# The second mixer of a two-layer decoder step: columns of the input projection reordered, cached key and value groups placed behind other tiles

**Profile.** The page is one execution under the profiler, slowest core; times in us unless marked ns, Lnnn a source line. Parts: engine busy times, 40 slices in busy tenths (PEclk is TensorE's granted clock), DMA queues, the critical chain, the costliest instruction groups (busy, mean ns, idle before and its releaser), DMA issues.

```text
span 1337.0 us, 28496 instructions
## 1 busy us (share of the span) xinstructions
PE 1309.9 (98%) x11612; PEld 1242.0 (93%) x11612; DVE 784.6 (59%) x1011; ACT 452.2 (34%) x600; POOL 545.0 (41%) x245
## 2 busy tenths in 40 slices
PE   9999999999999999999999988899999999999997
PEld 8999999999999999999999963489999999999996
DVE  2465768787655553223888968757787554440045
ACT  3521243443332232222424235554443323321123
POOL 3434333466655564334200020013465565564353
PEclk9999999999999999999999989999999999999998
DMA  7222232233333232222699989942233222332211
GB/s 261 92 70 74 79 93 72 69 111 82 97 97 94 83 122 87 96 86 64 231 357 317 310 292 404 396 157 82 79 95 94 82 91 94 94 114 87 87 44 64
DMA packets 84572, 180.53 MB, mean 135 GB/s; under 512 B 25993, under 2 KB 26122, under 8 KB 83986
## 3 DMA queue, kind: packets, MB, share of 16 engines
q1 hardware_dynamic: 83810, 175.57, 40.1%
q0 software_dynamic: 688, 3.92, 0.9%
HBM read 173.40 MB, written 6.05 MB: 134 GB/s over the span
## 4 chain that ended last, share of the span: by engine, by line
PE 92%; SPq 3%; DMA 2%; DVE 2%; issue 1%; ACT 0%; ACTq 0%; DVEq 0%
PE ps L1119 83%; SPq L385 2%; PE ps L1540 2%; DMA pages<-in_cache_v 1%; PE ps L1275 1%; PE ps L1637 1%; DMA x<-in_xt 0%; PE ps L1241 0%; PE ps L1511 0%; PE ps L1418 0%; DVE pj L2595 0%; PE ps L1658 0%; SPq L375 0%; PE ps L1624 0%; PE ps L1331 0%
## 5 line engine op out<-in xcount | busy, mean ns | idle before, releaser
L934 POOL TENSOR_TENSOR wl<-raw,wh 128x1024 fp32r<-128x1024 f32 (+1 forms) x163 | 451.6, 2771 | 499.9 <-ACT wh L446 494.3
L1119 PE MATMUL ps<-xh,wh 128*128 128x260 f32 x2112 | 433.5, 286 | 1.8 <-DVE xl L1927 1.4
L1119 PE MATMUL ps<-xl,wh 128*128 128x260 f32 x2112 | 428.0, 284 | 0.0
L1119 PE MATMUL ps<-xh,wl 128*128 128x260 f32 x2112 | 426.6, 284 | 0.0
L446 ACT ACTIVATE wh<-raw 128x1024 fp32r<-128x1024 f32 (+1 forms) x178 | 198.9, 1117 | 526.1 <-PE ps L1119 526.0
L1119 PEld LDWEIGHTS ps<-xh,wh 128*128 128x128 f32 x2112 | 329.4, 189 | 8.5 <-issue 5.0
L1119 PEld LDWEIGHTS ps<-xl,wh 128*128 128x128 f32 x2112 | 328.8, 189 | 0.0
L1119 PEld LDWEIGHTS ps<-xh,wl 128*128 128x128 f32 x2112 | 327.5, 189 | 0.0
L1119 PE MATMUL ps<-hh,wh 128*128 128x260 f32 x704 | 142.1, 283 | 0.0
L1119 PE MATMUL ps<-hh,wl 128*128 128x260 f32 x704 | 141.5, 282 | 0.0
L1119 PE MATMUL ps<-hl,wh 128*128 128x260 f32 x704 | 141.3, 282 | 0.0
(11 more groups left out here) (364 smaller groups left out, 1449.5 us busy)
## 6 DMA issues: line engine op xcount, KB each, us to landing
raw<-in_w_f_in SPq DMA_DIRECT2D x88, 512.0 KB, 3.6
pages<-in_cache_kt SPq DMA_DIRECT2D x128, 256.0 KB, 4.3
pages<-in_cache_v SPq DMA_DIRECT2D x128, 256.0 KB, 4.7
raw<-in_w_f_out SPq DMA_DIRECT2D x32, 704.0 KB, 4.1
raw<-in_w_ab_in SPq DMA_DIRECT2D x23, 512.0 KB, 3.6
raw<-in_w_cd_in SPq DMA_DIRECT2D x20, 512.0 KB, 5.2
raw<-in_w_ab_out SPq DMA_DIRECT2D x8, 512.0 KB, 3.5
raw<-in_w_cd_out SPq DMA_DIRECT2D x8, 512.0 KB, 6.4
```

Of the source, the lines that this page charges most:

```text
L934: nc.gpsimd.tensor_tensor(wl[:, j % SPLIT, 0:b * P], raw[:, j, 0:b * P], wh[:, j % SPLIT, 0:b * P].bitcast(F32), ALU.subtract).then_inc(w_ ...
L1119: mm = nc.tensor.matmul(out[h], w[:, slot, block_at * P:block_at * P + P], rows[k][:, HT * h:end if h else HT], start=start and a, stop=st ...
```

**Old kernel.**

| what | before |
| --- | --- |
| median of 3 runs | 1341.85 us (1339.4 to 1341.97) |
| the profiled execution's own time | 1338.81 us |
| its span in the trace | 1337.0 us |
| TensorE busy | 1309.9 us (98%) |
| VectorE / ScalarE / GpSimd busy | 784.6 / 452.2 / 545.0 us |
| read from memory | 173.40 MB |

**Computes.**

```python
def _mixer_cd(x, past, conv_prev, p):
    w_in, b_f, conv_w, conv_b, ln_g, ln_b, w_out = p
    ...
    q, k, v, f, a, gate = _split(x @ w_in, CD_SPLITS)
    q, k, v = hs(q), hs(k), hs(v)
    logf = jax.nn.log_sigmoid((f + b_f).astype(F32))
    if past is None:
        o_c = _fox_prompt(q, k, v, logf)
    else:
        o_c = _fox_sample(q, k, v, logf, *past)
    u = a * jax.nn.sigmoid(gate)
    y_d, conv_state = _causal_dwconv(u, conv_prev, conv_w)
    y_d = jax.nn.silu(_layernorm(y_d + conv_b, ln_g, ln_b))
    out = jnp.concatenate([o_c.reshape(b_, l_, -1), y_d], axis=-1) @ w_out

def _fox_sample(q, k, v, lf, k_past, v_past, lf_past):
    ...
    s_past = _fox_logits(q, k_past, c_new, c_past, qi, jnp.arange(p_len))
    s_new = _fox_logits(q, k, c_new, c_new, qi, qi)
    p = jax.nn.softmax(jnp.concatenate([s_past, s_new], axis=-1), axis=-1).astype(v.dtype)
    return (jnp.einsum('bhqk,bkhd->bqhd', p[..., :p_len], v_past)
            + jnp.einsum('bhqk,bkhd->bqhd', p[..., p_len:], v))
```

**Modification.** The projection's columns are put in the order queries, first half of gate and partner, keys, second half of gate and partner, values. The key groups go in threes and twos: four inside tile 5 (before its last two blocks), then 1, 3, 3, 2, 3, 3, 2, 3, 3, 2, 3 behind tiles 5 to 15. Eleven value groups go behind tiles 16 to 19 (3, 3, 2, 3), two stand ahead of the steps, and 19 lie within the first 13 steps (1, 1, 1, 3 in turn). The SyncE queue issues pages and weights in an order to match. The first half of the maxima is found in tiles 14 to 15 instead of 16 to 18, the second half behind tiles 17 to 19 instead of in steps 0 to 1; the queries, the taps, the staging of probabilities and the sample tokens' output are moved along, the last into step 14. The number of matmuls, bytes and taps stays the same.

```diff
@@ -46,12 +46,21 @@
...
 AB_V, AB_Q, AB_K, AB_CG, AB_HV, AB_BG, AB_G = 0, 4, 6, 8, 12, 16, 20
 CD_Q, CD_K, CD_V, CD_GATE, CD_A = 0, 4, 8, 12, 16
-CD_GROUPS = (CD_Q, CD_GATE, CD_A, CD_K, CD_V)
+CD_GROUPS = (CD_Q, CD_GATE, CD_K, CD_GATE, CD_V)
+GATE_TILES = (4, 6, 12, 14)
+TILES_GATED = {1: (0, 1, 1, 2), 2: (2, 2, 2, 2), 3: (2, 3, 3, 4), 4: (4, 4, 4, 4)}
 STEPS = 16
-TAPS_BESIDE = {(1, 2): 5, (1, 3): 3, (2, 0): 7, (2, 1): 5, (2, 2): 7, (2, 3): 5, (3, 0): 2, (3, 1): 4, (3, 2): 1, (3, 3): 6, (4, 0): 6, (4, 1): 7, (4, 2): 3, (4, 3): 3}
+TAPS_BESIDE = {(1, 2): 5, (1, 3): 3, (2, 0): 7, (2, 1): 7, (2, 2): 7, (2, 3): 7, (3, 0): 3, (3, 1): 2, (3, 2): 4, (3, 3): 4, (4, 0): 1, (4, 1): 7, (4, 2): 4, (4, 3): 3}
 STEP_TAPS = (5, 5, 5, 4, 5, 5, 4, 5, 4, 5, 4, 5, 4, 0, 0, 0)
 CONV_AT = 13
 UNIT_TILES = (3, 0, 2, 1)
+KEYS_WITHIN = 4
+KEYS_BEHIND = {5: 1, 6: 3, 7: 3, 8: 2, 9: 3, 10: 3, 11: 2, 12: 3, 13: 3, 14: 2, 15: 3}
+VALUES_BEHIND = {16: 3, 17: 3, 18: 2, 19: 3}
+VALUES_AHEAD = 2
+STEP_VALUES = (1, 1, 1, 3, 1, 1, 1, 3, 1, 1, 1, 3, 1, 0, 0, 0)
+QUERY_BESIDE = {6: 2, 7: 3, 9: 4, 10: 5, 12: 6, 13: 7}
+STAGED_IN = {2: 4, 4: 5, 6: 6, 8: 7}


...
...
@@ -376,41 +385,28 @@
...
                     skip_runtime_bounds_check_because=CLAMPED)[1]

-            def page_slot(cache, ids, count):
-
-                sp.wait_ge(pages_free, count + 1)
-                s = used_slot[0] % 4
-                used_slot[0] += 1
-                for g in range(4):
-                    sp.dma_start(pages[:, s, g, :], cache[bass.ds(ids[4 * s + g], 1)].rearrange("o p n -> p (o n)"))\
-                      .then_inc(page_in[s], 16)
-
-            used_slot = [0]
-
-            def weights_and_keys(i, name, k):
-
-                for j in range(4):
-                    if j % 2 == 0:
-                        ids = page_ids((i - 1) * 32 + 16 * (j // 2))
-                    for h in range(2):
-                        page_slot(A["cache_kt"], ids, (i - 1) * 8 + (2 * j + h))
-                    if name == "cd_in" or j < SPLIT:
-                        weight_slot(name, k, j)
-
-            with sp.Fori(1, 4) as i:
-                weights_and_keys(i, "cd_in", i + 1)
-            weights_and_keys(4, "cd_out", 0)
-
-            def values(b):
-                ids = page_ids(b * PAGES)
-                for s in range(4):
-                    page_slot(A["cache_v"], ids, b * 4 + (32 + s))
-
-            values(0)
+            def page_slots(first, behind):
+
+                for u in range(first, behind):
+                    if u % 4 == 0:
+                        of_batch[0] = page_ids(u // 4 % NB * PAGES)
+                    cache = A["cache_kt"] if u < 4 * NB else A["cache_v"]
+                    sp.wait_ge(pages_free, u + 1)
+                    for g in range(4):
+                        sp.dma_start(pages[:, u % 4, g, :], cache[bass.ds(of_batch[0][4 * (u % 4) + g], 1)].rearrange("o p n -> p (o n)"))\
+                          .then_inc(page_in[u % 4], 16)
+
+            of_batch, issued = [None], 0
+            for m in range(TILES_CD - 8 + SPLIT):
+                count = 3 if m == 3 else 2 if m < 4 else KEYS_BEHIND[m + 2]
+                page_slots(issued, issued + count)
+                issued += count
+                weight_slot("cd_in" if m < TILES_CD - 8 else "cd_out", 2 + m // 4 if m < TILES_CD - 8 else 0, m % 4)
+            beside = 4 * NB + 4 + sum(VALUES_BEHIND.values())
+            page_slots(issued, beside)
             sp.wait_ge(slot_used, SPLIT + PH["cd_in"][0] + TILES_CD)
             sp.dma_start(conv_state[:], A["conv_d_state"]).then_inc(state_in, 16)
-            with sp.Fori(1, NB) as b:
-                values(b)
+            page_slots(beside, 8 * NB)
             for j in range(SPLIT, RAW):
                 weight_slot("cd_out", 0, j)
...
@@ -788,9 +784,9 @@
...
             def gate_shifted(t):

-                act.wait_ge(cd_scaled, 4 + t + 1)
+                act.wait_ge(cd_scaled, 4 + 4 * (t // 2) + t + 1)
                 dst = pj2[:, CD_GATE + t, :]
-                nc.scalar.activation(dst, dst, ACT.Sigmoid, bias=wgb[:, 4 + 2 * t, 1:2]).then_inc(cd_done, 1)
+                nc.scalar.activation(dst, dst, ACT.Sigmoid, bias=wgb[:, GATE_TILES[t], 1:2]).then_inc(cd_done, 1)

             def score_rows_of(part):
...
@@ -834,15 +830,17 @@
...
                             shifted(0, t, t)
                     return
-                if i in (1, 2) and j % 2 == 0:
-                    gate_shifted(2 * i - 2 + j // 2)
-                elif i == 3:
-                    shifted(3, j, 8 + j)
+                if (i, j) == (4, 0):
+                    score_rows_of(1)
+                if i in (1, 3) and j % 2 == 0:
+                    gate_shifted(i - 1 + j // 2)
+                elif i == 2:
+                    shifted(2, j, 6 + j)
                 elif i == 4:
                     shifted(4, j, 12 + j)
-                if j == 3 and i in (2, 4):
-                    score_rows_of(i // 2 - 1)
-                if (i, j) == (4, 2):
+                if (i, j) == (2, 2):
+                    score_rows_of(0)
+                if (i, j) == (3, 3):
                     cached_exps(0)
                 if i == 1:
...
@@ -899,7 +897,7 @@
...
                     exps(n + 1)
                     probabilities(n + 1)
-                if n == 3:
+                if n == 0:
                     cached_exps(1)
                 if n in (CONV_AT + 1, CONV_AT + 2):
...
@@ -1121,14 +1119,14 @@
...

             def product(name, split=None, idx=None, ln=None, rows=x_rows, order=range(KD), behind_tile=None, behind_body=None,
-                        behind_slot=None, inside=None):
+                        behind_slot=None, inside=None, within=None):


...
                 end = T if ln is None else TX

-                def body(i, first_slots=False, behind=None):
+                def body(i, first_slots=False, behind=None, within=None):
                     for j in range(4):
                         n = s + i * 4 + j
...
@@ -1169,6 +1167,8 @@
...
                                 if nth == KD - 1:
                                     mm.then_inc(slot_used, 1)
+                                elif within and nth == KD - 3:
+                                    within(j)
                                 if first_slots and j == 3 and k == 3 and ln is not None:
                                     square_sums(ln)
...
@@ -1190,7 +1190,7 @@
...
                 if behind_tile:
                     for i in range(1, slots // 4):
-                        body(i, behind=lambda j, i=i: behind_tile(i, j))
+                        body(i, behind=lambda j, i=i: behind_tile(i, j), within=lambda j, i=i: within(i, j))
                     return
                 if idx is not None:
...
@@ -1520,27 +1520,15 @@
...
             def key_slots(i, j):

-                two, b = j // 2, 2 * i + j // 2 - 2
-                if (i, j) == (1, 0):
-                    return
-                if j % 2 == 0 or b == 0:
-                    if b == 0:
-                        pe.wait_ge(ln_std, 2)
-                    else:
-                        if b == 1:
-                            pe.wait_ge(decay_ready, 1)
-                        if b == 5:
-                            turn_scores(0)
-                    pe.wait_ge(q_staged, b + 1)
-                first, last = b % 4 == 0, b % 4 == 3
-                for s in range(4) if b == 0 else (2 * (j % 2), 2 * (j % 2) + 1):
-                    pe.wait_ge(page_in[s], 64 * b + 64)
-                    for pair in range(4):
-                        for g in range(4):
-                            mm = nc.tensor.matmul(ps[32 * g:32 * g + 32, 5 + 2 * (b // 4), P * s:P * s + P],
-                                                  q_wide[:, two, 32 * pair:32 * pair + 32], pages[:, s, g, P * pair:P * pair + P],
-                                                  start=first and s == 0 and pair == 0, stop=last and s == 3 and pair == 3)
-                    mm.then_inc(pages_free, 1)
+                m = 4 * i + j
+                if m == 14:
+                    self_scores()
+                first = KEYS_WITHIN + sum(KEYS_BEHIND.get(t, 0) for t in range(m))
+                for u in range(first, first + KEYS_BEHIND.get(m, 0)):
+                    key_slot(u)
+                first = sum(VALUES_BEHIND.get(t, 0) for t in range(m))
+                for u in range(first, first + VALUES_BEHIND.get(m, 0)):
+                    value_slot(u)
                 if (i, j) == (1, 1):

...
@@ -1553,16 +1541,44 @@
...
                     mm.then_inc(later_sum, 1)
                 if i == 2 and j % 2 == 0:
-                    forget_logits(two)
+                    forget_logits(j // 2)
                 elif i == 2:
-                    forget_parts_added(two)
-                if (i, j) == (4, 0):
-                    self_scores()
-                elif (i, j) == (4, 1):
+                    forget_parts_added(j // 2)
+                if m == 15:
```

(193 more changed lines are left out.)

**Predicted.** Two limits were said to take turns: TensorE behind the projection's tiles, then page transfers once values start. Gains of 6.2, 3.4 and 1 us, together about 10, less 4 given back, net 6: about 1336 us, range 1328 to 1344.

**Effect.** New time over old: 1.0032, so close to no change.

The changed kernel takes 1345.35 us (median of 20 runs, 1340.73 to 1348.32) against 1340.3 us before (20 runs, 1338.21 to 1342.66). The ratio is 1.0032, 95% interval 1.0023 to 1.0041: slower by 0.3%, outside the range given.

The account below looks back on a forecast made before the run.

Parts of the forecast that it names:

- TensorE's work does not shrink; only idle time can go: Between the first cached keys and the second output projection: moving 11 value groups, 1.07 us each, can save only idle time.
- The page waits of 6.2 us go: TensorE's waits for value pages, 6.2 us, lie on the path and were counted as gain.
- The clock's 3.4 us go: Stretch from 766 us, just behind the page waits: a clock of 0.90 over 34 us loses 3.4 us, counted as gain.
- 4 us come back through the softmax chain and VectorE: Attention steps: one value group instead of two hides 1.07 us less softmax chain, VectorE nears its limit; 4 us allowed as loss.
- The rival: Transfers beside the projection cannot pass some 340 GB/s; 47 MB take 139 us, 13 too long; about 1345 us; slower: 0.18.
- the early sample output: The earlier sample rows may save another 1 us.

Follow-up runs that it names:

- the halved change: The changed kernel with two of the four pages of each group transferred from the fifth group on: 1337.73 us, ratio 0.9986 to the kernel before.

**Why the prediction was wrong.**

It said 1336 us, a gain of 6 us; the change took 1345.35 us, 0.32% (4.3 us by the ratio) more than the kernel before.

**The main cause.** Two things went against the forecast. First, the waits for pages did not go: leaving out half of the page transfers saves 6.2 us in the changed kernel and 5.6 us in the kernel before, so the 6.2 us of the forecast were not gained. Its other terms, 3.4 and 1 us gained and 4 given back, come to about nothing; measured without the page waits they are a loss of 3.8 us. Most of that loss lies in the thinned steps: cached value groups were taken out of attention steps that did not get shorter by what was taken out, because VectorE's convolution taps were next to limit them, and were put behind projection tiles where TensorE was fully busy and every group costs its whole length. With half of the page transfers left out of both kernels, so that the changed one no longer waited for pages, it was still 3.8 us slower (ratios 0.9986 and 0.9958): in the profiles ten groups cost 9.6 us up to the last tile of the projection and shortened the stage behind it by 5.4 us. With the taps of the steps cut from 512 to 64 columns as well, the gap was 0.7 us (0.9923 and 0.9918). So about 3 of the 3.8 us hang on the taps, on the chain itself or by way of TensorE's clock, which falls in the waits behind them; these two were not separated. The ratios carry about 0.0014 either way each, and the differences between them are no better known than to some 2 us.

**"TensorE's work does not shrink; only idle time can go": right.** Up to the last tile the two kernels with half of the page transfers differ by 9.6 us, close to the 10.4 us that the ten groups take. (The forecast let 11 value groups leave the steps; nine did, and two had stood just ahead of them.)

**"The page waits of 6.2 us go": wrong, the step that failed first.** They moved. TensorE waits 3.9 us for keys beside the projection, where it had waited for nothing, and 3.0 us for values, and the saving by halved transfers shows that the bill is what it was. The forecast knew that a tile with three groups asks for 415 GB/s, averaged the demand over 14 tiles (375 GB/s), found it below the 404 GB/s of the steps and expected small waits. That average was the wrong measure: three of four slots are released in one burst, and from the first release it took 6.4 to 10.6 us until the awaited pages had landed, against a tile of 8.8 us. Of the 10.6 us, 4.7 were the queue's issuing and 5.9 the last transfer; which of the two sets the limit was not separated.

**"The clock's 3.4 us go": wrong.** The low clock came later and lasted longer. Summed over the stretches of 10 us from 800 to 870 us it gave away 8.5 us of full speed, idle time included (0.84, 0.82, 0.66 and 0.83 in four of them); before, 3.4 us in one. It fell behind a page wait of 2.10 us at 804 us and again behind waits of 0.7 and 1.6 us for the softmax at 818 to 821 us; there the same four matmuls of a value group took 1.51 to 1.87 us instead of 1.07, in part at the lower of TensorE's two levels, 1.2 GHz in place of 2.4. A page wait of 2.30 us at 666 us had left it at 1.00. The Trainium skill, "TensorE: Matmul & The Clock Gate", section "HAM oscillation — how this bites in real kernels", describes such a pattern, a wait for data that makes the next matmuls start at the half clock, with longer waits than these; the trace agrees at 804 us, with 1.51 us behind the 2.10 us wait, and not at 666 us.

How much of the loss is the clock's is open. For a large part speaks that the 20 runs of the changed kernel go with it, from 1347.80 us at a mean clock of 0.990 to 1340.73 and 1341.28 us at 0.997, the level of the kernel before. Against it speaks that 27 small matmuls in the waits lifted it from 0.84 to 1.00 (800 to 810 us) and from 0.66 to 0.83 (820 to 830 us) and the time stayed at 1.0032 of before; but they took 7.42 us of TensorE's time themselves. With the page transfers halved, 31 such matmuls brought 0.0019, some 2.5 us, and left the change 1.2 us behind the kernel before.

**"4 us come back through the softmax chain and VectorE": the right mechanism, a little too small.** With half of the page transfers left out, 5.0 us of the 10.4 came back in the profiles (10.4 less 5.4), a part of it perhaps the clock's. VectorE's busy share had been read (28.85 of 33 us), but not the order: in a step three taps of 0.66 us stand between a unit's maximum and its reciprocal and two more before the next maximum, so VectorE is on the chain before it is full. The chain showed it: 14.9% of its time from 792 to 893 us are taps, and from 834.7 to 842 us it runs through taps and maxima without a break. In the kernel before, the queue's page issues (27.6%) and the page transfers (16.1%) had the largest shares in this stage.

**The rival: near in time by luck.** It gave 1345 us, from transfers that cannot pass some 340 GB/s beside the projection. They can: the changed kernel reached 398 GB/s from 720 to 730 us and 404 GB/s from 750 to 760 us there. Its condition, pages late beside the projection, did come, but from bursts and refill times; and since pages cost both kernels about the same, they alone would have left the change about level with the kernel before.

**What was not tried.** Of the early sample output (1 us in the forecast), the reordered columns and the earlier second maxima no run was made by itself. Putting only the value groups back into the steps gave 1349.67 us, because the transfers then stand still from 780 to 790 us, so it does not separate the parts either.

**What to carry to other kernels.**

Work that fills a wait is nearly free where it stands; moved to where the engine is busy it costs its full length, and the stage it left shortens only down to its next limit. Before moving it, follow that stage's chain with the filler taken out in thought, here maximum, taps, reciprocal, probabilities, and put a number on it. Judge a ring of few slots by release to landing against the time between bursts, not by mean bandwidth.

**What the runs showed of the hardware.**

Some taps on VectorE were nearly twice as long beside GpSimd's work. In the halved change, in order of time (start, length, engine, line, operation):

```profile
802.68 3.88 DVE L2414 SCALAR_TENSOR_TENSOR pj<-upad_flat,par,pj 128x512 f32<-128x512 f32 x3
803.61 2.40 POOL L1052 TENSOR_TENSOR prod_d<-conv_state,par 128x960 f32<-128x960 f32 x1 [41.44 <-DMA conv_state<-in_conv_d_state]
...
821.41 2.07 DVE L2414 SCALAR_TENSOR_TENSOR pj<-upad_flat,par,pj 128x512 f32<-128x512 f32 x3
```

Three taps took 3.88 us while GpSimd multiplied the convolution state, and 2.07 us without it. Not all of GpSimd's work did this: in the kernel before, three taps took 2.06 us from 799.5 us, beside its additions of 128x480. The Trainium skill, "GPSIMD Engine Reference", section "1. Specifications", says that GpSimd's interfaces to the on-chip memory are shared with VectorE and that the two contend where a VectorE instruction has two inputs there, as a tap does; the trace agrees for the multiplication, with 3.88 us against 2.07. The work on GpSimd waits for a transfer that is issued only when the projection ends, so in the changed kernel it fell into the first steps (812.7 to 821 us), where VectorE was on the chain.
